# A streaming-encoder block on one core: the last two fronts made as one

## What was changed

The fronts of tiles 2 and 3 are made together, as one of 256 tokens. Each of their weight units is loaded once and used for both tiles. Gates and branch products are 256 columns wide, eight gate units and four branch units in all; the output product takes four units cut by columns of `w_out`, each used for both tiles, and starts when all of `mixm` is there. Query units are used for tile 2 and at once for tile 3, whose scores ACT keeps in `sc_last`. The number of loads is 96.

Their attention is one sequence of 16 heads, from step 25 of tile 0 to step 10 of tile 1. The pair's gates, branches and outputs stand in steps 9 to 23 of tile 1, its norm in step 24. No front is left for tile 2 and tile 3. In tile 1, `BY_DVE` gives one row a batch to DVE in steps 1 to 8 and two in steps 9 to 22. Four wide slots (not six) lie in `front`, and they are used from tile 2 on; `mixm`, `h2_last`, `sc_last` and others lie in `front` too.

```diff
-WIDE = 6
+WIDE = 4
...
-FOLD_AT, NORM_AT = 23, 24
+PRIME_AT, FOLD_AT, NORM_AT = 16, 23, 24
 BY_DVE = [2 if b < 16 else 1 if b < FOLD_AT else 0 for b in range(NBATCH)]
+BY_DVE += [0 if b < 1 else 1 if b < 9 else 2 if b < FOLD_AT else 0 for b in range(NBATCH)]
+BY_DVE += [0] * (2 * NBATCH)
+PAIR_AT = NORM_AT + 1
...
-        k = r - (TILES - 1) * SEL
+        k = r - (TILES - 2) * SEL
...
+        mixm = front[:, 3072:5120].rearrange("p (k n) -> p k n", k=DC)
+        sgm = front[:, 5632:6656].rearrange("p (k n) -> p k n", k=2)
+        h2_last = front[:, 8192:9216]
+        h2T_last = front[:, 9216:10240].rearrange("p (c n) -> p c n", c=DC)
+        sc_last = front[:, 10240:12288].rearrange("p (h n) -> p h n", h=HEADS)
+        oTm = front[:, 11264:12288].rearrange("p (c t n) -> p c t n", c=PAIRS, t=2)
+        qh_last = front[:, 12288:12544]
...
+        def acc_of(j):
+
+            return h2[:, (j + 1) % 2, :]
+
+        def h2_of(j):
+
+            return h2_last if j == TILES - 1 else h2[:, j % 2, :]
+
+        def staging(j):
+
+            return (x1[:, 0, :], h2[:, 1, :], h2[:, 0, :], x1[:, 1, :])[j]
...
+        PAIR_GATES = {9: (0,), 10: (1,), 12: (2, 3), 14: (4,), 15: (5,), 17: (6,), 18: (7,)}
+        PAIR_BRANCHES = {11: 0, 13: 1, 16: 2, 19: 3}
+        PAIR_OUTS = {20: 0, 21: 1, 22: 2, 23: 3}
...
+            elif j < 2:
+
+                n = NBATCH * j + b - PAIR_AT
+                stages = [((2 + m // SB_HEADS, (m % SB_HEADS,)) if 0 <= m < 2 * SB_HEADS else (2, ()))
+                          for m in (n, n - 1, n - 2)]
+                before.get("values", nothing)(*stages[2])
+                before.get("logits", nothing)(*stages[0])
+                if j == 1:
+                    if b == NORM_AT:
+                        before.get("pair norm", nothing)()
+                    if b == FOLD_AT:
+                        before.get("fold", nothing)(j)
+                    for d in PAIR_GATES.get(b, ()):
+                        before.get("pair gates", nothing)(d)
+                    if b in PAIR_BRANCHES:
+                        before.get("pair branches", nothing)(PAIR_BRANCHES[b])
+                    if b in PAIR_OUTS:
+                        before.get("pair out", nothing)(PAIR_OUTS[b])
+                one_batch()
+                after.get("values", nothing)(*stages[2])
+                after.get("sums", nothing)(*stages[1])
+                after.get("logits", nothing)(*stages[0])
+                after.get("weights", nothing)(*stages[1])
...
+            def pair_gates(d):
+                load(UNIT_C + 4 * (d // 2) + d % 2, gm_mm, d + 1)
+
+            def pair_branches(d):
+                load(UNIT_C + 4 * d + 2, bm_mm, 2 * (d + 1))
+
+            def pair_out(o):
+                load(UNIT_C + UNIT_G + HEADS + o, om_mm, o + 1)
...
-                    pool.wait_ge(x1_mm, 4 * TILES)
+                    pool.wait_ge(om_mm, 4)
...
+            def load_pair():
+
+                eng.wait_ge(out_stored, 16)
+                load_residual(2)
+                eng.wait_ge(v_done, by_pe_before(NBATCH) + 1)
+                load_residual(3)
...
+            def pair_gates(d):
+
+                s = sgm[:, d % 2, :]
+                eng.wait_ge(gm_mm, d + 1)
+                if d >= 2:
+                    eng.wait_ge(mixm_ready, d - 1)
+                link(activation(s, pf[:, d % 2, :], ACT.Exp, scale=-1.0))
+                link(activation(s, s, ACT.Ln, bias=1.0))
+                activation(s, s, ACT.Exp, scale=-1.0).then_inc(gm_ready, 1)
+
+            def pair_out(o):
+
+                eng.wait_ge(om_mm, o + 1)
+                copy(x1[:, :, 256 * o:256 * o + 256], px[:, 0:512].rearrange("p (t n) -> p t n", t=2)).then_inc(om_ev, 1)
+
+            def pair_root():
+
+                scratch = square_scratch(1)
+                eng.wait_ge(om_ev, 4)
+                link(activation(scratch, x1[:, 0, :], ACT.Square, accum_out=ss2[:, 0:1]))
+                link(activation(scratch, x1[:, 1, :], ACT.Square, accum_out=ss2[:, 1:2]))
+                rsqrt_mean(rs2[:, 0:2], ss2[:, 0:2], ss2[:, 0:2]).then_inc(rs2_ready, 1)
...
+                if f == 2:
+                    copy(qh_last, pf[:, 3, 0:256])
...
+            def pair_branches(d):
+
+                for k in (2 * d, 2 * d + 1):
+                    eng.wait_ge(gm_ready, k + 1)
+                    eng.wait_ge(bm_mm, k + 1)
+                    s = sgm[:, k % 2, :]
+                    link(dve.tensor_tensor(s, s, pf[:, 2 + k % 2, :], ALU.mult))
+                    dve.tensor_tensor(mixm[:, k, :], s[:, 0:256], s[:, 256:512], ALU.add).then_inc(mixm_ready, 1)
+
+            def pair_norm():
+
+                eng.wait_ge(rs2_ready, 3)
+                for t in range(2):
+                    dve.scalar_tensor_tensor(out=h2_of(2 + t), in0=x1[:, t, :], scalar=rs2[:, t:t + 1], in1=g2_b[:],
+                                             op0=ALU.mult, op1=ALU.mult).then_inc(h2_ready, 1)
...
+            def pair_gates(d):
+
+                w = w_unit[next_unit()]
+                if d >= 2:
+                    eng.wait_ge(gm_ready, d - 1)
+                for half in range(2):
+                    for c in range(DC):
+                        ins = mm(pf[:, d % 2, 256 * half:256 * half + 256], w[:, c, half * P:(half + 1) * P],
+                                 hT[:, c, P:3 * P], start=(c == 0), stop=(c == DC - 1))
+                ins.then_inc(gm_mm, 1)
+
+            def pair_branches(d):
+
+                w = w_unit[next_unit()]
+                eng.wait_ge(o_ev, SB_HEADS * TILES)
+                for k in (2 * d, 2 * d + 1):
+                    if d > 0:
+                        eng.wait_ge(mixm_ready, k - 1)
+                    for g in range(2):
+                        for c in range(CC):
+                            src = yaT[:, c, P:3 * P] if g == 0 else oTm[:, c].rearrange("p t n -> p (t n)")
+                            ins = mm(pf[:, 2 + k % 2, 256 * g:256 * g + 256],
+                                     w[:, CC * g + c, (k % 2) * P:(k % 2 + 1) * P], src,
+                                     start=(c == 0), stop=(c == CC - 1))
+                    ins.then_inc(bm_mm, 1)
+
+            def pair_out(o):
+
+                w = w_unit[next_unit()]
+                eng.wait_ge(mixm_ready, 2 * PAIRS)
+                eng.wait_ge(res_in, 16 * TILES)
+                if o > 0:
+                    eng.wait_ge(om_ev, o)
+                for t in range(2):
+                    to = px[:, 256 * t:256 * t + 256]
+                    mm(to, ident[:], x1[:, t, 256 * o:256 * o + 256], start=True, stop=False, skip_group_check=True)
+                    for k in range(DC):
+                        ins = mm(to, mixm[:, k, P * t:P * t + P], w[:, k, :], start=False, stop=(k == DC - 1),
+                                 skip_group_check=True)
+                ins.then_inc(om_mm, 1)
...
+                if f == 2:
+                    eng.wait_ge(h2T_ready, TILES)
+                    if h > 0:
+                        eng.wait_ge(scl_ready, h)
+                    for t in range(2):
+                        for c in range(DC):
+                            mm(pf[:, 3, t * P:(t + 1) * P], w[:, c, t * P:(t + 1) * P], h2T_last[:, c, :],
+                               start=(c == 0), stop=(c == DC - 1))
...
+    units += [unit(w_out, (256 * o, 256 * o + 256)) for o in range(4)]
```

More of the change, by code:

```diff
@@ L236, in by_dve @@
         def by_dve(n):
-            return BY_DVE[n] if n < NBATCH else 0
+            return BY_DVE[n]
         def by_dve_before(n):
@@ L253, in query_bank @@
         def query_bank(f, h):
[L255 to L260, removed]
+            return pf[:, 3, :] if f == 0 and (h < 2 or 4 * h - 7 >= PRIME_AT) else px[:, 512:1024]
         def two_banks(u):
@@ L346, in step @@
             else:
-                piece = (f, (b - 26) // 4, (b - 26) % 4)
-            picks = piece[0] < TILES
+                piece = (j + 1, (b - 26) // 4, (b - 26) % 4)
+            asked = (j, 2 + (b - 1) // 4) if b < 25 else (j + 1, (b - 25) // 4)
+            asks = b % 4 == 1 and asked[0] < TILES - 1
+            scored = piece[2] == 0 and piece[0] < TILES - 1
             def one_batch():
@@ L405, in step @@
             else:
                 one_batch()
-                if picks:
-                    after.get("topk", nothing)(*piece)
             if asks:
-                after.get("query", nothing)(*heads)
-            if picks:
+                after.get("query", nothing)(*asked)
+            if scored:
+                after.get("scores", nothing)(piece[0], piece[1])
+            if piece[0] < TILES:
                 after.get("softmax", nothing)(*piece)
@@ L680, in _ @@
                            "values": attended, "gate units": gates, "root": root, "norm": norm, "query": query,
-                           "residual": load_residual, "softmax": softmax, "root of": root_of, "tile": store, "end": last})
```

(17 more changed lines are left out.)

170 lines of the change are left out of this document (94 added, 76 removed).

## The program it belongs to

```python
h = rmsnorm(x0, norm1_g);  proj = h @ w_in            # 528 tokens, 5120 columns
y_a = (b_a * causal_dwconv(c_a * u_a, conv_w)) @ w_branch_a
y_b = stick_breaking_attention(q, k, v) @ w_branch_b  # 8 heads of 64
mixed = sigmoid(gate_a) * y_a + sigmoid(gate_b) * y_b
x1 = x0 + mixed @ w_out
h2 = rmsnorm(x1, norm2_g)
# experts: per token 8 heads, each the top 16 of 128 x 128 product keys
s = einsum(h2 @ peer_w_q, subkeys); score, idx = top16(top16(s[0]) + top16(s[1]))
act = gelu(h2 . u_tab[idx]);  x2 = x1 + sum(softmax(score) * act * v_tab[idx])
out = rmsnorm(x2)[16:]
```

## Where the time went without the edit

| | |
|---|---|
| time, median of 3 runs | 1777.14 us (1769.72 to 1777.45) |
| the profiled execution: time; span | 1779.37 us; 1777.6 us |
| PE busy | 1588.6 us, 89% |
| DVE busy | 1159.4 us, 65% |
| ACT busy | 350.6 us, 20% |
| gathers (q0) | 536.90 MB |
| weights and inputs (q1) | 128.53 MB |
| copies of `py` at a tile's end (L843) | first at 636.5 us, last at 1440.0 us |

### Its profile

How to read it: one execution, slowest core, us unless ns; L and a number is a source line. 1 busy time by engine, 2 the same in 40 slices (tenths; PEclk the granted TensorE clock), 3 DMA queues, 4 the chain that set the end, 5 groups by cost and what they waited for, 6 DMA issues and landing times.

```text
span 1777.6 us, 18583 instructions
## 1 busy us (share of the span) xinstructions
PE 1588.6 (89%) x6440; PEld 960.8 (54%) x6440; DVE 1159.4 (65%) x3388; ACT 350.6 (20%) x1016; POOL 616.1 (35%) x520
## 2 busy tenths in 40 slices
PE   8998899999987799998998889999898888888877
PEld 7886565656763346664654356566554433444423
DVE  0303786878666777865657766765657777777774
ACT  1312111221112123211112123311112111111111
POOL 0000333324423443443334433433334345454440
PEclk9999999999999899999998999999998899899998
DMA  7456999879999999999999998899999999999994
GB/s 288 164 194 263 422 392 362 338 300 380 421 421 421 421 410 385 373 418 421 411 421 421 421 375 336 312 414 420 421 420 421 417 422 421 421 421 421 421 421 179
DMA packets 95054, 672.39 MB, mean 378 GB/s; under 512 B 10608, under 2 KB 12656, under 8 KB 13936
## 3 DMA queue, kind: packets, MB, share of 16 engines
q0 software_dynamic: 73728, 536.90, 73.8%
q1 hardware_dynamic: 19040, 128.53, 18.4%
q10 hardware_dynamic: 2192, 5.77, 0.9%
HBM read 669.07 MB, written 2.10 MB: 378 GB/s over the span
## 4 chain that ended last, share of the span: by engine, by line
PE 62%; DMA 27%; DVE 7%; ACT 2%; issue 1%; POOL 1%; POOLq 0%; DVEq 0%; ACTq 0%
PE py L1096 29%; DMA rows<-table,idx 13%; DMA front<-table,idx 13%; PE pf L945 8%; PE pf L1015 6%; PE pf L1026 3%; DVE rows L847 3%; PE pf L1065 3%; PE pf L938 2%; PE px L1045 2%; PE pf L977 2%; PE px L1065 2%; PE px L991 2%; PE pf L960 2%; PE pf L972 1%
## 5 line engine op out<-in xcount | busy, mean ns | idle before, releaser
L1096 PE MATMUL py<-rows,diag 128*128 128x512 f32 x1700 | 811.0, 632 | 140.9 <-ACT diag L511 140.8
L493 POOL DMA_INDIRECT rows<-table,idx x464 | 563.0, 1213 | 1077.8 <-PE py L1096 776.5
L847 DVE CUSTOM_DVE_ANT_0 rows<-rows,h 128x1024 f32<-128x1024 f32 x464 | 551.5, 1222 | 198.6 <-DMA rows<-table,idx 196.8
L1096 PEld LDWEIGHTS py<-rows,diag 128*128 128x128 f32 x1700 | 334.8, 202 | 564.1 <-issue 386.3
L511 ACT ACTIVATE g_exp<-g_arg 128x4 f32<-128x4 f32 x128 | 26.2, 205 | 978.0 <-DVE g_arg L856 978.0
L511 ACT ACTIVATE diag<-ident,coef 128x128 f32<-128x128 f32 x473 | 152.2, 390 | 83.1 <-DVE coef L860 81.8
L945 PE MATMUL pf<-front,wring 128*128 128x144 f32 (+1 forms) x640 | 148.4, 392 | 2.5 <-DVE front L697 2.5
L945 PEld LDWEIGHTS pf<-front,wring 128*128 128x128 f32 x640 | 101.4, 193 | 44.8 <-issue 3.6
L1015 PEld LDWEIGHTS pf<-front,wring 128*128 128x128 f32 x1024 | 116.6, 193 | 3.7 <-issue 3.7
L1015 PE MATMUL pf<-front,wring 128*128 128x128 f32 x1024 | 117.5, 276 | 0.0
L1096 PE MATMUL py<-front,diag 128*128 128x512 f32 x192 | 93.6, 640 | 17.5 <-ACT diag L511 17.5
(11 more groups left out here) (126 smaller groups left out, 1309.6 us busy)
## 6 DMA issues: line engine op xcount, KB each, us to landing
wring<-weights SPq DMA_DIRECT2D x120, 1024.0 KB, 9.0
rows<-table,idx POOLq DMA_INDIRECT x464, 13.5
x<-x ACTq DMA_DIRECT2D x4, 512.0 KB, 6.9
out<-x ACTq DMA_DIRECT2D x4, 512.0 KB, 7.9
front<-xT ACTq DMA_DIRECT2D x1, 1536.0 KB, 7.5
sk_sb<-sk SPq DMA_DIRECT2D x1, 1024.0 KB, 17.1
front<-table,idx POOLq DMA_INDIRECT x48, 27.3
front<-xT SPq DMA_DIRECT2D x1, 576.0 KB, 4.5
```

The source lines that it names most:

```text
L493: nc.gpsimd.indirect_dma_start(out=row_of(SEL * j + at), out_offset=None, in_=table, in_offset=bass.IndirectOffsetOnAxis(ap=idx[:, j % 2, ...
L847: ins = dve.tensor_tensor_reduce(out=row[:, 0:D], in0=row[:, 0:D], in1=h2[:, j % 2, :], scale=1.0, scalar=0.0, op0=ALU.mult, op1=ALU.add, ...
L1096: ins = mm(py[:, 512 * half:512 * half + 512], diag[:, BATCH * u + s, :], row[:, D + 512 * half:D + 512 * half + 512], start=False, stop=F ...
```

## Timing with the edit

Run time went down by 3.7%.

The changed kernel takes 1710.1 us (median of 4 runs, 1709.1 to 1712.35) against 1776.87 for the kernel before: a ratio of 0.9628, 95% interval 0.9613 to 0.9643. Its profiled execution has a span of 1708.8 us where 1708.6 was forecast. The same code run again later gave 1708.9.

The account below looks back on a forecast made before the run. It took DMA at about 421 GB/s as the bound, except PE in attention stretches and PE with DVE in tile 0's mixed stretch. 8 + 3 + 4 - 79 - 5 = -69 gave 1710 us, forecast range 1694 to 1721.

Parts of the forecast that it names:

- The reading by GB/s: Whole span: GB/s steady at 418 to 422 is a DMA ceiling; where it drops, PE sets the pace or waits with DVE.
- the signs that were named: After tile 1, GB/s 418 to 422 until the last transfers; tile 2 about 328 us; tile 0's end some 85 us.
- Tile 0, batches 25 to 31: Tile 0's end, 77.34 us before: seven steps of tile 2's attention come in, +8, bounds +5 and +12.
- the lower bound's reason: Tile 0, batches 25 to 31: only +5 if the ring's ten slots soak up about one row's 2.49 us.
- Tile 1, batches 0 to 8: Tile 1's attention steps, 108.04 us before: PE's sum 107.2, DVE hides its new rows; +3, bounds -1 and +9.
- Tile 1, batches 9 to 24: Tile 1's pair gates, branches and output, 208.78 us before: PE, DVE and DMA nearly full; +4, bounds 0 and +41.
- The stall of "about 3": Tile 1, before the output: PE waits for DVE's last mixing, behind batch 20's row products, one stall of about 3 us.
- VectorE's wait for the roots: Tile 1, batch 24: DVE waits for both tiles' roots, rows queued behind, about 2.5 us later; ten slots hold a batch and more.
- Tile 2, the split: Tile 2, 406.6 us before: -79, of which 22 loads gone are 54.8 and PE-bound attention gone 24.4.
- Tile 1 overfull: Rival: tile 1's batches 9 to 24 leave the DMA floor, +15 to +41 instead of +4, time 1721 to 1747; chance 0.23.
- The loads were not hidden: Denies the rival that the ring's round trip set the pace, so removing 60 us of loads brings nothing, 1770; chance 0.05.
- The lower clock in tile 2: Rival: PE idling in tiles 2 and 3 falls to 1.2 GHz, +243 us, about 1953; chance 0.03.

## Looking back

### Why the prediction came out, and where it did not

**What held.** The reading by GB/s. Tile 2 and tile 3 are bound by DMA once the front is gone from them; they were forecast at -84 together and measured -84.4. The loads' price of 2.49 is 2.55 by the loads put back. PE's busy time in tile 2 was put at 268 us and is 287.80; DMA set the pace, so this miss cost nothing. Of the signs that were named one came only in part: after tile 1 the GB/s by slice is 411 to 422, lower in tile 3's last slices than the 418 forecast. Ten slots in place of fourteen don't make tile 3 longer (311.75 us for 312.56), and why it is lower stays open.

**What was luck.** That the whole came out within half a microsecond. The errors of +2.5 at tile 0's end and -2.4 at tile 1's start cancel, and the +3.6 below is made of terms that missed both ways. The sum was also taken from an execution 2.5 us above the median of the kernel before (1779.37 against 1776.87): the medians differ by 66.8, not 69.

**Tile 0, batches 25 to 31: +10.5, not +8.** The step that failed is the count behind two terms of the sum, "Seven steps of 11.36" and "the first two steps have no value products yet, 2 x 1.02 less": seven steps' logits and five steps' values. The chain of waits of the changed kernel over this stretch (L1244 are queries, L1255 scores, L1270 the start of tile 1's sum; the others as above):

```profile
564.50 3.57 PE px L1244 x32
568.07 1.09 PE pf L1080 x8
569.16 7.06 PE py L1280 x16
576.22 0.89 PE pf L1092 x8
577.11 1.30 PE pf L1097 x6
578.41 0.44 PE px L1255 x4
...
589.20 1.02 PE px L1111 x8
...
651.03 1.08 PE pf L1080 x8
652.12 1.91 PE py L1270 x4
```

The window 564.92 to 652.73 holds seven batches' products, but eight steps' logits and six steps' values: at its start the logits of batch 25 are still to come, and at its end the next tile's first are done. That is 1.08 and 1.02 more than the sum had, then 0.61 of L1270 falls into it and 0.42 of the first query falls out: 85.5 + 2.3 = 87.8, which is the length. The prices were right, and PE has no gap; the ends of the window were counted wrong. The ring soaked nothing up, so the lower bound's reason had no effect.

**Tile 1, batches 0 to 8: +0.6, not +3.** PE's sum was forecast at 107.2 and is 108.63, without a gap. The rest of the +3 was kept for PE waiting for VectorE, and that wait did not come. What I had not seen is how exactly the row fits: VectorE's cover of 3.44 us fell to 0.8 on the mean (6.9 in nine steps), less than one row, and two rows cost 5.8 us more. The forecast that VectorE hides its new rows is right for one row a batch and would have been wrong for two.

**Tile 1, batches 9 to 24: +3.6 for +4, out of terms that missed both ways.** The excess stands where the forecast put it, in the first two steps, which still hold attention. PE's busy time was forecast at 205.4 and is 200.41, VectorE's at about 175 and is 171.89. PE's rows by line, before and after:

```profile
L1096 PE MATMUL py<-rows,diag 128*128 128x512 f32 x256 | 120.0, 624 | 13.5 <-ACT diag L511 13.5
```

```profile
L1280 PE MATMUL py<-rows,diag 128*128 128x512 f32 x143 | 65.8, 606 | 9.5 <-ACT diag L565 9.5
```

28 rows fewer took 54.2 us off, not 48.1: in the stretch before a row cost 120.0 / 64 = 1.88 on the mean, more than the 1.72 of a row in a run of work without waits. The stall of "about 3" before the output came as it was described. The chain of the changed kernel at that place (L1213 adds the residual, L1215 are the output's products), and VectorE's last mixing (timeline):

```profile
897.81 3.70 PE py L1280 x8
901.51 2.45 issue
903.97 1.19 PE px L1213 x2
905.16 4.58 PE px L1215 x16
909.74 0.43 PE px L1213 x2
910.17 3.45 PE px L1215 x16
```

```profile
903.44 0.42 DVE L879 TENSOR_TENSOR front<-front 128x256 f32<-128x256 f32 x1
```

PE's 2.45 us under "issue" end 0.11 us behind the last mixing, 903.44 + 0.42 = 903.86, for which the output's code waits: a wait that the profile names by no releaser can be found by what ends there on another engine. The output's products took 1.9 us more than their price behind it (1.19 and 4.58 for 0.43 and 3.45). VectorE's wait for the roots was put at "about 2.5 later than now"; it is 5.7 us long for 1.3 before, so 4.4. The slots covered it, as had been forecast: GB/s stands at 423 from 953 to 966 us.

**Tile 2, the split.** The sum of -79 is right and its two halves are not separate causes: "22 loads gone here are 54.8" holds only because PE's front work goes too. Put back into the changed kernel, 22 loads are 56.1 of the 78.1, and PE's front work the other 22.0; taken from the kernel before, 16 loads brought only 17.7.

**The rivals.** Tile 1 overfull did not come about, but it is 10 us of PE's work away, as the runs with fewer rows show. The loads were not hidden. The lower clock in tile 2 did not come about either: 0.96 was granted, and 0.93 in tile 3, for 0.94 before.

### What to carry to other kernels

Read the bound stage by stage, and then ask what stands second there: two parts of a change that bring 18 and 7 us alone brought 67 together here, so a part tried alone and found to bring little isn't refuted. A sum of one engine's work over a window is only as good as the count at the window's two ends. Work handed to a second engine is free up to that engine's wait in one step, read from the timeline, and costs its full price from there.

### What the runs showed of the hardware

The granted clock falls and comes back within microseconds. Windows of the changed kernel: before the stall, behind it, and after:

```profile
898.00:901.50 3.50, 3.50 (x8) 1.25 (x7) 3.33 (x10) 0.05 (x1) 0.93 (x1) 1.00 1.01 419
903.90:906.00 2.10, 2.03 (x5) 1.71 (x6) 2.10 (x3) 0.00 (x0) 1.61 (x2) 0.50 1.02 421
906.00:909.70 3.70, 3.70 (x16) 3.15 (x15) 3.29 (x12) 0.20 (x1) 0.00 (x0) 0.82 1.01 414
910.00:913.60 3.60, 3.60 (x18) 3.17 (x17) 3.52 (x8) 0.69 (x2) 0.00 (x0) 1.00 1.02 423
```

PE had waited 2.45 us, and 1.83 before its last rows; then it was granted 0.50, the lower of its two levels, and 2.4 GHz again by 910. By these windows 2.10 us at 0.50 lose 1.05 us and 3.70 at 0.82 another 0.67, which is most of the 1.9. The Trainium skill, "TensorE: Matmul & The Clock Gate", section "HAM oscillation — how this bites in real kernels", says that waits between bursts bring the clock down; the trace agrees here for some microseconds, and the mean of 0.96 over tile 2 shows how little of the time that is. With the rows alone, 0.88 was granted in tile 1's batches 9 to 24 and it cost nothing, as DMA set the pace at 421 GB/s. It costs where other work waits for PE: 3 us in the last batch of tile 2 in the run with ten slots.
